# A mixture-of-experts encoder block on one core: expert 0 as the fixed first unit, and narrower width classes

### What is the reference?

```python
def _moe(h, w_router, b_router, w_gate_up, b_gate_up, w_down, b_down):
    logits = (hf @ w_router).astype(jnp.float32) + b_router
    top_val, top_idx = lax.top_k(logits, TOP_K)          # 4 of 32
    gates = jax.nn.softmax(top_val, axis=-1)
    ...
    def expert_block(args):
        tok, e = args
        xb = hf[tok]
        act = _clamped_swiglu(xb @ w_gate_up[e] + b_gate_up[e])
        return act @ w_down[e] + b_down[e]
    ...
    out = jnp.zeros((n_tok, D)).at[sorted_tok].add(sorted_gate[:, None] * y_sorted)

x = x + _moe(_rmsnorm(x, norm_ffn_g[l]), ...)
```

### What does the change do?

The classes become 64, 72, 80, ... 256, and all classes of up to 128 columns, 128 itself too, use halves of 64. Unit 0 is expert 0 whatever its width (the sorting key of row 0 of the table is set to zero), and the other units follow by width. As its expert is known beforehand, its six slots are loaded within phase b: slots 0 to 3 behind attention products of the last tile, slots 4 and 5 behind the last tile's output projection. GpSimd loads its list of rows and gathers 256 rows without waiting for the table. In TensorE's code the chain of comparisons that starts the first unit is reached again from any body whose next unit is narrower.

```diff
--- before.py
+++ after.py
@@ -67,8 +67,7 @@
     return eng.dma_start(m.w[i][:], src.rearrange("(k p) n -> p k n", p=P))
 
 
-NARROW = (96, 112)
-WIDTHS = NARROW + tuple(range(P, UNIT + 1, 8))
+WIDTHS = tuple(range(P // 2, UNIT + 1, 8))
 HALF = P // 2
 SECOND = [(0, P)] + [(c, n) for c, n in enumerate(WIDTHS) if n > P]
 FEW = 8
@@ -119,16 +118,17 @@
     pool.wait_ge(m.idx_in, n)
 
 
+def rows_of(nc, m, d, b, n=P):
+
+    nc.gpsimd.indirect_dma_start(m.xg[0:n, b, :], None, d.h[:],
+                                 bass.IndirectOffsetOnAxis(ap=m.idx[0:n, b, 0:1], axis=0)).then_inc(m.xg_in[b], 16)
+
+
 def gather(nc, m, d, unit):
 
-    def some(b, n=P):
-
-        nc.gpsimd.indirect_dma_start(m.xg[0:n, b, :], None, d.h[:],
-                                     bass.IndirectOffsetOnAxis(ap=m.idx[0:n, b, 0:1], axis=0)).then_inc(m.xg_in[b], 16)
-
-    some(0)
+    rows_of(nc, m, d, 0)
     width = field_of(nc.gpsimd, m, 2, unit, len(WIDTHS) - 1)
-    by_width(nc.gpsimd, width, SECOND, lambda n: some(1, max(n - P, FEW)))
+    by_width(nc.gpsimd, width, SECOND, lambda n: rows_of(nc, m, d, 1, max(n - P, FEW)))
 
 
 def lay_out(nc):
@@ -793,6 +793,18 @@
                     sp.wait_ge(th_mm, tile.m)
                     sp.wait_ge(sq2_a, tile.m)
                     sp.dma_start(xa[:], d.x[rows(tile), :]).then_inc(x_in, 16)
+                if tile.last:
+                    sp.wait_ge(sc_mm[HEADS - 1], TILES)
+                    sp.wait_ge(qz_v[1], TILES)
+                    sp.wait_ge(yb_p, TILES)
+                    first_weights((0, 1))
+                    sp.wait_ge(av_mm[HEADS - 1], TILES)
+                    first_weights((2, 3))
+
+            def first_weights(slots):
+
+                for i in slots:
+                    expert_weights(sp, m, d, i, 0).then_inc(m.c_w[i], 16)
 
             def carry(i, tile):
                 sp.wait_ge(x2_v[1], tile.n)
@@ -803,6 +815,10 @@
                     after(sp, tr_mm, tile)
                     after(sp, h3_a, tile)
                 sp.dma_start(xb[:], xa[:]).then_inc(x2_in, 16)
+                if tile.last:
+                    biases()
+                    sp.wait_ge(pr_mm[1], TILES)
+                    first_weights((4, 5))
 
             def project_x(i, tile):
                 if i == 1:
@@ -821,16 +837,10 @@
                 sp.dma_start(m.rawd[:], rows_.rearrange("(r p) c -> p r c", p=P)).then_inc(raw_in, 16)
 
             run(sp, {"project_b": lambda i, tile: load_x(i, tile) if i == 0 else None, "project_x": project_x,
-                     "scale_r": scale_r, "query": lambda i, tile: carry(i, tile) if i == 1 else None},
-                biases, TILES + 1)
+                     "scale_r": scale_r, "query": lambda i, tile: carry(i, tile) if i == 1 else None})
             sp.wait_ge(x3_out, 16 * TILES)
             sp.wait_ge(h3_out, 16 * TILES)
 
-            sp.wait_ge(tab_v, 1)
-            sp.wait_ge(m.idx_in, 16)
-            e = field_of(sp, m, 0, 0, E - 1)
-            for i in range(2):
-                expert_weights(sp, m, d, i, e).then_inc(m.c_w[i], 16)
 
         @block.gpsimd
         def _(pool):
@@ -881,10 +891,7 @@
                 pool.sem_inc(met_p, 1)
                 nc.gpsimd.iota(m.row[:], [[0, 1]], base=0, channel_multiplier=1, allow_small_or_imprecise_dtypes=True).then_inc(t_consts, 1)
                 nc.gpsimd.iota(m.ef[:], [[1, E]], base=0, channel_multiplier=0, allow_small_or_imprecise_dtypes=True).then_inc(t_consts, 1)
-                k = len(NARROW)
-                nc.gpsimd.iota(m.widths[:, 0:k], [[NARROW[1] - NARROW[0], k]], base=NARROW[0], channel_multiplier=0,
-                               allow_small_or_imprecise_dtypes=True).then_inc(t_consts, 1)
-                nc.gpsimd.iota(m.widths[:, k:], [[8, len(WIDTHS) - 1 - k]], base=P, channel_multiplier=0,
+                nc.gpsimd.iota(m.widths[:], [[WIDTHS[1] - WIDTHS[0], len(WIDTHS) - 1]], base=WIDTHS[0], channel_multiplier=0,
                                allow_small_or_imprecise_dtypes=True).then_inc(t_consts, 1)
                 nc.gpsimd.iota(m.classes[:], [[1, len(WIDTHS)]], base=0, channel_multiplier=0,
                                allow_small_or_imprecise_dtypes=True).then_inc(t_consts, 1)
@@ -897,9 +904,10 @@
             pool.wait_ge(scat, 16 * TOPK * TILES)
             pool.wait_ge(pads, 16 * 2 * (PAD // P))
             pool.wait_ge(h3_out, 16 * TILES)
-            pool.wait_ge(tab_v, 1)
-            slots_of(nc, m, d, 0, 16)
-            gather(nc, m, d, 0)
+            pool.dma_start(m.idx[:], d.slots[0:UNIT, :].rearrange("(b p) c -> p b c", p=P)).then_inc(m.idx_in, 16)
+            pool.wait_ge(m.idx_in, 16)
+            for b in range(UB):
+                rows_of(nc, m, d, b)
 
         @block.tensor
         def _(pe):
@@ -1320,7 +1328,7 @@
 
             dve.drain()
             dve.wait_ge(cnt_mm, 1)
-            dve.wait_ge(t_consts, 7)
+            dve.wait_ge(t_consts, 6)
             nc.vector.tensor_copy(m.cnt[:], att[:, 0:E])
             dve.drain()
             nc.vector.tensor_scalar(m.nun[:], m.cnt[:], float(UNIT), 1.0, ALU.is_gt, ALU.add)
@@ -1363,6 +1371,8 @@
             dve.drain()
             nc.vector.tensor_scalar(m.upto[:], m.classes[:], key, None, ALU.is_ge)
             nc.vector.scalar_tensor_tensor(key, key, float(P), m.row[:], ALU.mult, ALU.add)
+            dve.drain()
+            nc.vector.scalar_tensor_tensor(key, m.row[:], 1.0, key, ALU.is_ge, ALU.mult)
             dve.drain()
             nc.vector.tensor_scalar(m.keyd[:], m.ident[:], key, None, ALU.mult).then_inc(key_v, 1)
             nc.vector.memset(m.nint[:], 0)
@@ -1414,11 +1424,6 @@
         @block.sync
         def _(sp):
             count = n_units(sp)
-            e = expert_of(sp, 0)
-            for b in range(UB):
-                sp.wait_ge(xg_in[b], 16)
-            for i in range(2, SLOTS):
-                expert_weights(sp, m, d, i, e).then_inc(w_in[i], 16)
             with sp.Fori(1, count) as u:
                 e = expert_of(sp, u)
                 before = sp.snap(u)
@@ -1512,7 +1517,7 @@
 
             def columns(n):
 
-                return ((0, P),) if n >= P else ((0, HALF), (HALF, HALF))
+                return ((0, P),) if n > P else ((0, HALF), (HALF, HALF))
 
             def gate_up(n, u1, w1):
                 pe.wait_ge(yT_a[4], u1)
@@ -1593,19 +1598,24 @@
             pe.reg_mov(at, 0)
             entry = nc.cur_bb
 
-            def go(width, own, following, name):
+            width_reg = pe.alloc_register("width_of_next")
+            pe.reg_mov(width_reg, width_of(pe, 0))
+            pe.br("any_width")
+
+            def go(own, following, name):
 
                 here = [(k, f"width{k}") for k in own] + [(following, f"on_{name}")] * (following < len(WIDTHS))
                 for k, body in here + [(k, f"width{k}") for k in range(following + 1, len(WIDTHS))]:
-                    pe.br_eq(width, k, on_true=body, on_false=f"{name}_not{k}")
+                    pe.br_eq(width_reg, k, on_true=body, on_false=f"{name}_not{k}")
                     nc.switch_bb(f"{name}_not{k}")
-                pe.br("no_more")
+                pe.br("any_width")
                 if following < len(WIDTHS):
                     nc.switch_bb(f"on_{name}", parent=entry)
                     pe.addr_align(bass.FETCH_BLOCK_INSTRUCTIONS, offset=0, max_nops=0)
                     pe.br(f"width{following}")
 
-            go(width_of(pe, 0), (), 0, "first")
+            nc.switch_bb("any_width", parent=entry)
+            go((), 0, "any")
             for c, n in enumerate(WIDTHS):
                 with nc.body(f"width{c}", parent=entry, valid_engines=[pe.engine]):
                     u = pe.snap(at, min_val=0, max_val=MAX_UNITS - 1)
@@ -1616,7 +1626,8 @@
                     pe.reg_add(at, at, 1)
                     pe.br_lt(at, count, on_true=f"again{c}", on_false="no_more")
                     nc.switch_bb(f"again{c}")
-                    go(next_width, (c,), c + 1, f"past{c}")
+                    pe.reg_mov(width_reg, next_width)
+                    go((c,), c + 1, f"past{c}")
             nc.switch_bb("no_more", parent=entry)
             turn_last(n_units(pe) + 1)
 
```

### What does the profiler show before the change?

How to read it: one execution, slowest core, us unless ns; L and a number is a source line. 1 busy time by engine, 2 the same in 40 slices (tenths; PEclk the granted TensorE clock), 3 DMA queues, 4 the chain that set the end, 5 groups by cost and what they waited for, 6 DMA issues and landing times.

```text
span 2540.9 us, 55393 instructions
## 1 busy us (share of the span) xinstructions
PE 2390.6 (94%) x22689; PEld 2079.6 (82%) x22690; DVE 929.7 (37%) x2550; ACT 590.2 (23%) x1425; POOL 268.3 (11%) x328
## 2 busy tenths in 40 slices
PE   7999996899999739999999999999999999999997
PEld 4768674455555429999999999999999999999997
DVE  1333232344444324445444434334333333332221
ACT  2111111234333212332222221221222111111111
POOL 0000001011111111111111111011011100000000
PEclk9999997999999869999999999999999999999998
DMA  8500004100100149999999988888877776666630
GB/s 310 63 13 17 0 1 173 62 34 34 43 34 34 57 144 371 370 374 367 342 341 328 315 293 292 282 291 287 276 269 258 266 265 232 225 228 224 216 122 16
DMA packets 239901, 499.84 MB, mean 197 GB/s; under 512 B 16768, under 2 KB 19352, under 8 KB 239792
## 3 DMA queue, kind: packets, MB, share of 16 engines
q1 hardware_dynamic: 223568, 452.90, 49.5%
q0 software_dynamic: 16224, 45.34, 8.8%
HBM read 460.58 MB, written 33.42 MB: 194 GB/s over the span
## 4 chain that ended last, share of the span: by engine, by line
PE 61%; issue 1%; DVE 0%; POOL 0%; DVEq 0%; POOLq 0%; ACT 0%; ACTq 0%
PE c_gu L1528 38%; PE c_gu L1548 19%; PE c_y L1502 2%; PE c_tr L1495 2%; POOL out L1435 0%; DVE c_gu L1654 0%; DVE xT L1659 0%; DVEq L1412 0%; DVE y L1667 0%; ACT yT L1647 0%; POOLq L111 0%; POOLq L104 0%; DVEq L1677 0%; ACTq L1647 0%; POOLq L1453 0%
## 5 line engine op out<-in xcount | busy, mean ns | idle before, releaser
L1528 PE MATMUL c_gu<-xT,w 128*64 128x96 f32 (+10 forms) x11264 | 975.4, 274 | 24.6 <-issue 24.6
L1528 PEld LDWEIGHTS c_gu<-xT,w 128*64 128x64 f32 (+1 forms) x11264 | 964.8, 165 | 30.8 <-issue 30.5
L1548 PE MATMUL c_gu<-aT,w 128*64 128x96 f32 (+10 forms) x5632 | 492.6, 273 | 0.3 <-issue 0.2
L1548 PEld LDWEIGHTS c_gu<-aT,w 128*64 128x64 f32 (+1 forms) x5632 | 477.0, 161 | 6.8 <-issue 4.6
L1642 ACT ACTIVATE sg<-g 128x256 f32<-128x256 f32 x256 | 106.7, 417 | 872.8 <-DVE g L1682 872.8
L1667 DVE TENSOR_SCALAR y<-c_y,cur 128x512 f32<-128x512 f32 x128 | 93.2, 749 | 530.8 <-PE c_y L1502 530.3
L1682 DVE TENSOR_SCALAR g<-c_gu,bg 128x256 f32<-128x256 f32 x256 | 123.8, 484 | 405.2 <-PE c_gu L1528 398.0
L1647 ACT ACTIVATE yT<-c_gu,bd 128x256 f32<-128x256 f32 x256 | 121.5, 474 | 332.2 <-PE c_gu L1548 332.2
L388 PE MATMUL a_cv<-hT,w_in_sb 128*128 128x128 f32 x1536 | 175.8, 277 | 1.3 <-DVE hT L547 1.3
L388 PEld LDWEIGHTS a_cv<-hT,w_in_sb 128*128 128x128 f32 x1536 | 174.5, 194 | 1.7 <-DVE hT L547 1.7
L126 POOL DMA_INDIRECT xg<-h_rows,idx x66 | 63.4, 961 | 841.0 <-PE c_tr L1495 816.1
(11 more groups left out here) (268 smaller groups left out, 1756.9 us busy)
## 6 DMA issues: line engine op xcount, KB each, us to landing
w<-in_w_gate_up SPq DMA_DIRECT2D x128, 2048.0 KB, 9.5
w<-in_w_down SPq DMA_DIRECT2D x64, 2048.0 KB, 9.0
xin<-in_x SPq DMA_DIRECT2D x16, 512.0 KB, 14.6
w_in_sb<-in_w_in SPq DMA_DIRECT2D x1, 6144.0 KB, 17.8
w_xkv_sb<-in_w_xkv SPq DMA_DIRECT2D x2, 2048.0 KB, 13.9
w_in_sb<-in_w_in SPq DMA_DIRECT2D x1, 4096.0 KB, 30.1
w_out_sb<-in_w_out SPq DMA_DIRECT2D x1, 4096.0 KB, 25.7
xin<-xin SPq DMA_DIRECT2D x8, 512.0 KB, 2.9
```

The lines of the kernel that those rows point to most:

```text
L1528: last = nc.tensor.matmul(gup[at:at + m_, j % 4, half * UNIT:half * UNIT + n], w[i][:, k, c + 2 * at + half:c + 2 * (at + m_):2], xT[:, k, ...
L1548: last = nc.tensor.matmul(gup[at:at + m_, i % 4, 0:n], w[s_][:, k, c + at:c + at + m_], aT[:, k, 0:n], start=(k == 0), stop=(k == FS - 1))
```

### How fast was the old version?

| | before |
|---|---|
| time, median of 3 runs | 2554.45 us |
| the profiled execution's own time | 2542.42 us |
| its span | 2540.9 us |
| mean granted TensorE clock | 0.977 |
| TensorE busy (matmul) | 2390.6 us, 94% |
| VectorE busy | 929.7 us, 37% |
| ScalarE busy | 590.2 us, 23% |
| GpSimd busy | 268.3 us, 11% |
| moved by DMA | 499.84 MB, mean 197 GB/s |
| matmuls of gate and up (L1528) | 11264, 975.4 us |
| matmuls of down (L1548) | 5632, 492.6 us |

### What did the forecast say?

The prediction took TensorE to set the time in the experts, with DMA engines already full in 96-column units. Savings of 7 + 10 + 5 + 12 less 8 for jumps gave 26 us, so 2528 us, range 2508 to 2546.

### What happened to the run time?

New time over old: 1.0063, so slower.

| | before | after |
|---|---|---|
| time, median | 2554.39 us (6 runs) | 2567.7 us (6 runs, 2558.57 to 2571.31) |
| ratio to before | | 1.0063, 95% interval 1.0043 to 1.0083 |
| the profiled execution's own time | 2542.42 us | 2571.31 us |
| its span | 2540.9 us | 2569.8 us |
| mean granted TensorE clock | 0.977 | 0.964 |

The kernel became 0.6% slower. The medians lie 13.3 us apart, the two profiled executions 28.9 us, as the one before is as fast as the fastest of its six timed executions (2542.65 us) and the one after is the slowest of its six; a part of what separates the two profiles is therefore not the change.

The account below looks back on a forecast made before the run.

Parts of the forecast that it names:

- TensorE sets the time in the experts, eight columns are worth 2.5 us: In the experts, TensorE is busy 178.5 of 182 us in 96-column units; eight columns are worth about 2.5 us.
- Three units drop to 104 columns and save 7 us; two or three drop to 120, together 10 us: Wider expert units: three at 104 columns save 7 us; five of 128, with two or three at 120, save 10 us.
- The six narrowest save 5 us, since full DMA engines allow no unit under 35 us: Six 96-column expert units: at 380 GB/s none goes under about 35 us; 1.2 us each, some 5 us together.
- The seam gains 12 us, as nothing waits for the table any more and code arrives sooner: Attention-to-experts seam: earlier row list and barrier, issue wait 6.67 to about 4 us, first unit about 3 us faster; together 12 us.
- The early weights cost attention nothing: During attention the DMA engines are almost idle, so the weights' 12 MB move then; no cost was charged.
- Two more jumps over unused classes, 8 us: Between expert units: about two more jumps, one from expert 0 back, each 3.44 us issue and some 1.7 us slow matmuls; 8 us.
- The way to slower: Narrow units starve on full DMA engines, row lists and gathers late, five 5 us jumps, last attention tile delayed: 2570 us; slower 0.05.

### Why was the prediction wrong?

Forecast were 2528 us, in a range of 2508 to 2546 us, with a chance of 0.79 for faster by over 0.5% and of 0.05 for slower; measured were 2567.7 us, 0.6% slower. The main cause: TensorE's code. The change spreads the six narrowest units over five bodies of unrolled code, four of which run only once. The code of a body comes through DMA engines that the weights already fill, and a narrow body that is passed once, and followed by another, is done before the code has come: TensorE stops inside it and ahead of the next. Those six units took 244.1 us after the change, and 223.2 us before it. With the columns of before, five copies of the code took 246.2 us for them and one body 219.3 us; with only 64 columns in a single body they took 203.3 us. With half of the weight bytes, the five bodies of the change took 204.9 us.

The instruction queue's own row (packets, MB, share) shows the transfers. In the change, from 1010 to 1254 us:

```profile
q8 instruction: 35, 0.57, 1.0%
```

In the kernel that computes 64 columns for all six units in one body, from 999 to 1202 us:

```profile
q8 instruction: 7, 0.11, 0.2%
```

Five bodies of 7 packets, against one. A packet is 0.57 MB / 35 = 16 KB, and a body that repeats at once fetched next to nothing (1 packet in the 29.5 us of the second unit of 72 columns, 7 in the 44.3 us of the following one). In a unit of 80 columns 128 matmuls took 4.65 us, and each block of 128 then cost 1.57 to 1.65 us of waiting, so a block came every 6.3 us. Seven of them are 44 us, and that is what a body passed once took with another narrow one behind it, whatever its columns: 44.3, 44.8 and 43.7 us for 80, 88 and 96, and 42.4 us for 64, the first of them.

The Trainium skill, page "Runtime: NRT & Kernel Launch", section "Instruction fetch mechanics", says that an engine's instruction memory is refilled in 16 KiB blocks of 256 instructions by a queue of its own, and that crossing a block is mostly hidden. The size of a packet and the places of the stops, 128 matmuls with their weight loads apart, agree; the hiding holds for the body of 112 columns and fails in the narrow ones. The same page puts TensorE's instruction memory at 128 KiB. By that figure a body of 7 blocks, an estimated 112 KiB, stays in when it repeats, and the trace agrees: the third to sixth units of the single body of 64 columns fetched no packet.

Point by point:

- "TensorE sets the time in the experts, eight columns are worth 2.5 us". Right for bodies that repeat: units of 104 columns took 38.7 us, of 112 41.2 us, of 128 in halves 46.2 us (46.1 forecast).
- "Three units drop to 104 columns and save 7 us; two or three drop to 120, together 10 us". Too large. Three did drop to 104, but the entry into that body cost 4.27 us of waiting and a first stretch at half the clock (granted 0.50, 5.40 us for 64 matmuls instead of 3.08 us), and the two groups of 104 and 112 saved 3.9 us in all. Only one of five dropped to 120, and the five saved 3.3 us. Together 7 us instead of 17.
- "The six narrowest save 5 us, since full DMA engines allow no unit under 35 us". This is the step that failed. It has two errors. The floor is higher: with a single body of 64 columns, units settled at 36.9 and 37.4 us, at 372 GB/s and with waits for gate-and-up weights of up to 4 us each, so there was nothing to gain under 96 columns in a long row of such units. And the engines that are full with weights also carry the code, which the forecast never charged to units inside a body: the six lost 20.9 us, a miss of 26 us and the greater part of the 40 us in all.
- "The seam gains 12 us, as nothing waits for the table any more and code arrives sooner". Half right. From the table to the first expert matmul it took 22.8 us instead of 28.25 us. The end of the barrier behind the table moved by 4.8 us, where 6.7 us were forecast. The wait ahead of the first expert matmul was to shrink to 4 us and stayed at 6.00 us (6.67 us before) although the DMA share from 945.5 to 965 us was 0.12, so full engines did not make that one. The first unit was 4.9 us above its normal time, before 5.9 us. Together that is 6 us. With the classes of before and the new seam the ratio was 0.9986, interval 0.9961 to 1.001, which shows neither gain nor loss.
- "The early weights cost attention nothing". Held: with them, and with the classes of before, the table came at 924.54 us, without them at 924.45 us.
- "Two more jumps over unused classes, 8 us". The price of a jump was there (3.44 us of issue into the 168-column body in both kernels), but unused classes were not the point. Entering a used one from another narrow body cost 4.3 to 6.0 us of waiting when that body had run only once (2.9 us from 120 to 128 columns), and 1.0 to 1.3 us when it had run twice or more. The jump back from expert 0 cost 2.07 us.
- Two terms of the sum were also loosely multiplied out: six units at 1.2 us are 7 us and not 5, and two jumps at 3.44 and 1.7 us are 10 us and not 8. The two slips cancel.
- The way to slower was named at 2570 us with a chance of 0.05, with the right place, full DMA engines and jumps, but with rows, weights and the attention tile as what comes late. Rows and attention did not; the code did. That its figure lies near the measured one is luck.

What stays open: why the entry after a body that ran once is so much dearer than after one that repeated, and why a first pass behind a repeated body costs little. The first pass over 112 columns, behind three units of 104, took 41.22 us, no more than the second, though it fetched 7 packets too. That a chain of single passes lets the fetch fall behind fits this, but is argued, not shown. Open is also what makes the 6.0 us ahead of the very first unit, where the DMA engines were almost idle. Classes of 96, 104, 112, 120 and 128 columns alone were not tried.

### What carries over to other kernels?

An unrolled copy of a loop body can have a price of its own when it is passed only once. It is highest where the body is short in time, the DMA engines are full, and one such copy follows another: here 6.7 us for each copy more of a body of 96 columns, against 2.5 us for eight columns less, so a class has to be run by several units before it pays. A first pass with a second one right behind it cost 9 us with 64 columns, 1.5 us with 96 and nothing with 112. Read the DMA share of a stretch before shortening TensorE's work there, and ask not only whether the data can keep up but also whether the code can. Where idle time says "issue" at fixed instruction counts, compare those counts with the places where data is waited for, and look at the instruction queue's packets.

### What did the hardware show that was not expected?

- A body of TensorE's code that repeats at once costs next to no new transfers (0 or 1 packet); the first pass of a narrow body took 6 or 7 packets of 16 KB, and with the weights moving a block came every 6.3 us.
- In the change, stops of 4.3 to 6.0 us between narrow bodies were followed by half the clock: after one of 5.99 us it was granted 0.50 from 1052.7 to 1056 us and 1.00 from 1058 us on. The first 64 matmuls took 4.11 us instead of 2.22 us with 72 columns and 5.40 us instead of 3.08 us with 104, so such a stop costs about 2 us more than it lasts.
- One and the same code, hundreds of microseconds ahead of the change, ran at a granted clock of 0.64 in one execution and 1.00 in others (471 to 480 us), which cost 6.4 us by 701 us; the table came 10 us later. The kernel with five copies of 96 columns showed the same drop (0.65, table at 934.06 us), the one with half of the weight bytes, which has the same code up to there, did not (1.00, 924.32 us). Two profiles can differ by this much without a difference in the code.
